# Prompt attention: query tiles of a head in the order 0, 7, 1, 6, 2, 5, 3, 4

## The chip, the cores and the metric

The kernel runs on one core of a Trainium2 chip. The metric is the device time of one execution in microseconds (us). The core's engines are TensorE (PE; its weight loads are shown apart as PEld), VectorE (DVE), ScalarE (ACT), GpSimd (POOL) and the DMA queues, here mostly fed by SyncE (SP). They run side by side and meet only at semaphores.

## The reference, cut to what matters

A two-layer decoder trunk: one gated-DeltaNet layer and one sparse-attention (NSA) layer, each followed by a SwiGLU feed-forward net. It is run for a prompt of 1024 rows and for 8 short samples. The change lies in the attention of the prompt in the NSA layer. For each head and each query tile of 128 rows:

```
s_c = q . kc ; p_c = masked_softmax(s_c) ; o_c = p_c @ vc        # 63 compressed blocks
s_s = q . ks ; p_s = masked_softmax(s_s) ; o_s = p_s @ vs        # selected blocks
s_w = q . kw ; p_w = masked_softmax(s_w) ; o_w = p_w @ vw        # window of 512 rows
o   = g0 * o_c + g1 * o_s + g2 * o_w
```

With 1024 rows there are 16 blocks of 64 and the top 16 of them are selected, so the selected branch is plain causal attention over all rows up to the query's own.

## The kernel before

The stage `prompt_attention` treats the 16 heads as 8 pairs `t` (one head of each of the two key groups `g`; "head" means such a pair below). The 1024 query rows are 8 tiles `i` of 128. A head is 17 steps: one step `c` (compressed branch of all 8 tiles of a head), and for each tile a step `s` (causal branch) and a step `w` (window branch). A step of tile `i` has `count(k)` key blocks of 128: `i + 1` for `s`, and `min(i + 1, 5)` for `w`. So widths run from 128 to 1024 columns for `s` and from 128 to 640 for `w`. I write s7 for the step `s` of tile 7, and s7 has 8 blocks.

The list `steps` sets the order on every engine. It goes tile 0 to tile 7, with the next head's `c` put between s2 and w2. Before, the order in a head is s0 w0 s1 w1 s2 c w2 s3 w3 s4 w4 s5 w5 s6 w6 s7 w7.

All engines walk that list in a software pipeline that is written out by hand:

- **PE**, at iteration k: the scores of step k (`scores`, L2577, with bf16 mask matmuls L2567 and L2569 ahead of them), then the products with V of step k-4 (`products_of`, L2621), then the transposes of the probabilities of step k-3 (`turns_of`, L2603, and for `w` one product L2606 of the compressed branch).
- **DVE**: the row maxima of step k (`maxima`, L2659 for `s` and `w`; four operations at L2655 and L2656 for `c`), the coefficients of step k-1 (L2677, L2678; for `c` L2669 to L2674), and then the copies out of PSUM (`keep`, L2692) of the step k-3.
- **ACT**: the exponentials of step k (L2721), the scaling of one half of a `w` step (L2729), the finished output tile of step k-4 (`output`, L2750), and its share of the copies (L2743).
- **POOL**: the scaling of the probabilities of each step by the coefficients (L2775, two instructions for `s`, one for `w`; L2770 for `c`).

Three rules set who waits:

- Scores go to two PSUM banks for each group. A step of more than 4 blocks takes both, a narrower one takes one (`held`), and a bank is free when the exponentials of the step that used it last are done (`bank_free`). For a wide step that means the exponentials of the step just ahead, and so it does for a narrow step right behind a wide one.
- The transposes of a step go in groups of 4 to 3 PSUM banks in turn. A group may start when the group three before it was copied out. Copies go in turn to DVE ("v") and ACT ("a"), by the list `keeper`.
- `turns_of(k)` waits until POOL has scaled step k. `products_of(k)` waits for the copies, and for an `s` step also for the output tile before it (`od`).

Of the kernel before, what the change touches and what calls it, by code (L numbers as in the profile page):

```python
# [21 lines left out]
HG = 8  # L22
# [109 lines left out]
def take(c, cols):  # L132

    a = c.work[:, c.at:c.at + cols]
    c.at += cols
    assert c.at <= c.W, c.at
    return a
# [29 lines left out]
def sems(nc, ctx, c, *names):  # L167
    c.n += 1
    new = [nc.alloc_semaphore(f"{n}_{c.n}") for n in names]
    c.open_sems += new  # L170
    return new
# [2266 lines left out]
def prompt_attention(c, a):  # L2438
# [2 lines left out]
    c.at = a.free  # L2441
    QT = TP // P
    BF16 = mybir.dt.bfloat16
    steps = [(0, "c", None)]
    for t in range(HG):
        for i in range(QT):
            steps.append((t, "s", i))
            if i == 2 and t + 1 < HG:
                steps.append((t + 1, "c", None))
            steps.append((t, "w", i))  # L2450
    NK = len(steps)
# [3 lines left out]
    pts = [dead[:, n * 512:(n + 1) * 512] for n in range(RING)]  # L2455
    low = [a.rows[:, n, 2 * P:3 * P].bitcast(BF16) for n in range(4)]
    ident_low, causal_low, far_low = low[0][:, 0:P], low[0][:, P:2 * P], low[1][:, 0:P]
    cmp_low = [low[2 + x][:, 0:4 * NCMP] for x in range(2)]
    probs = {"s": [[take(c, TP) for g in range(2)] for _ in range(2)], "w": [[take(c, 5 * P) for g in range(2)] for _ in range(2)]}
# [7 lines left out]
    def first_block(i):  # L2467
        return max(0, i - 4)

    def count(k):  # L2470
        t, kind, i = steps[k]
        return i + 1 if kind == "s" else i + 1 - first_block(i)

    def buf(k, g):
        return probs[steps[k][1]][steps[k][2] % 2][g]

    def slot(k):
        return 2 * (steps[k][2] % 2) + (steps[k][1] == "w")

    def groups(k):  # L2480

# [17 lines left out]
    def scores_at(k, g):  # L2499
        return c.ps[:, 1024 * g + 512 * held[k][0]:1024 * (g + 1)]  # L2500
# [27 lines left out]
    with ExitStack() as ctx:  # L2528
        low_ready, sc0, sc1, mx0, mx1, ex0, ex1, cst, cf, scaled, wscaled, tr, kv, ka, multiplied, od = sems(
            nc, ctx, c, "masks_ready", "scores0_done", "scores1_done", "maxima0_ready", "maxima1_ready", "probs0_ready", "probs1_ready",  # L2530
            "chain", "coefficients", "probs_scaled", "window_probs1_scaled", "group_turned", "group_kept_vector", "group_kept_scalar",
            "group_multiplied", "output_kept")
        sc, mx, ex = (sc0, sc1), (mx0, mx1), (ex0, ex1)

        with nc.Block() as block:
            @block.tensor
            def _(pe):
                def bank_free(k, g):
                    for m in freed_by[k]:
                        if steps[m][1] == "c":  # L2540
                            pe.wait_ge(mx[g], m + 1)
                        else:
                            pe.wait_ge(ex[g], m + 1)

                def scores(k):
                    t, kind, i = steps[k]
                    if kind == "c":
                        for g in range(2):
                            bank_free(k, g)
                            for x in range(2):  # L2550
                                pe.matmul(scores_at(k, g)[:, x * 4 * NCMP:(x + 1) * 4 * NCMP], ident_low, cmp_low[x], start=(x == 0), stop=False,
                                          skip_group_check=True)
                        pe.nop(nofuse=True)
                        for i in range(QT):
                            for g in range(2):
                                r = slice(g * DH, (g + 1) * DH)
                                mm = pe.matmul(scores_at(k, g)[:, i * NCMP:(i + 1) * NCMP],
                                               a.qTf[r, t * NT + i * P:t * NT + (i + 1) * P], a.kc[r, 0:NCMP], start=False, stop=True,
                                               skip_group_check=True)
                                if i == QT - 1:  # L2560
                                    mm.then_inc(sc[g], 1)
                        return
                    w0 = 0 if kind == "s" else first_block(i)
                    n = count(k)
                    for g in range(2):
                        bank_free(k, g)
                        pe.matmul(scores_at(k, g)[:, (n - 1) * P:n * P], ident_low, causal_low, start=True, stop=False, skip_group_check=True)  # L2567
                        if kind == "w" and i >= 4:
                            pe.matmul(scores_at(k, g)[:, 0:P], ident_low, far_low, start=True, stop=False, skip_group_check=True)  # L2569
                    pe.nop(nofuse=True)  # L2570
                    tile = 2 if kind == "s" else 4
                    for o in range(0, n * P, 512):
                        m = min(512, n * P - o)
                        masked = o + m == n * P or (kind == "w" and i >= 4)
                        for g in range(2):
                            r = slice(g * DH, (g + 1) * DH)
                            mm = pe.matmul(scores_at(k, g)[:, o:o + m], a.qTf[r, t * NT + i * P:t * NT + (i + 1) * P],  # L2577
                                           a.kvT[r, tile, w0 * P + o:w0 * P + o + m], start=not masked, stop=True, skip_group_check=True)
                            if o + m == n * P:
                                mm.then_inc(sc[g], 1)  # L2580

                def group_kept(k, x):
                    if keeper[k, x] == "v":
                        pe.wait_ge(kv, kept_count[k, x])
                    else:
                        pe.wait_ge(ka, kept_count[k, x])

                def turns_of(k):

                    t, kind, i = steps[k]  # L2590
                    pe.wait_ge(scaled, k + 1)
                    if kind == "w":
                        pe.wait_ge(wscaled, scaled_by_scalar[k])
                        if i == 0:
                            for x in range(2):
                                group_kept(step_of_c[t], x)
                    pe.nop(nofuse=True)
                    for x, gr in enumerate(groups(k)):
                        if order[k, x] >= 3:
                            group_kept(*by_order[order[k, x] - 3])  # L2600
                        for m, (n, g) in enumerate(gr):
                            src = pc[:, n, :] if kind == "c" else buf(k, g)[:, n * P:(n + 1) * P]
                            mm = pe.transpose(turn_bank(k, x)[:, m * P:(m + 1) * P], src, const(c, "ident"))  # L2603
                        mm.then_inc(tr, 1)
                    if kind == "w":
                        pe.matmul(bank(c, 7)[:, 0:P], a.vcp, pcts[t % 2][:, i, :], start=False, stop=False, skip_group_check=True)  # L2606

                def products_of(k):
                    t, kind, i = steps[k]
                    if kind == "c":  # L2610
                        return
                    if kind == "s" and t * QT + i:
                        pe.wait_ge(od, t * QT + i)
                    w0 = 0 if kind == "s" else first_block(i)
                    col = 3 if kind == "s" else 5
                    for x, gr in enumerate(groups(k)):
                        group_kept(k, x)
                        pe.nop(nofuse=True)
                        for m, (n, g) in enumerate(gr):
                            f = slice(g * DH, (g + 1) * DH)  # L2620
                            mm = pe.matmul(bank(c, 7)[f, 0:P], a.rows[:, w0 + n, col * P + g * DH:col * P + (g + 1) * DH],  # L2621
                                           ring(k, x)[:, m * P:(m + 1) * P], start=(kind == "s" and n == 0),
                                           stop=(kind == "w" and n == count(k) - 1), skip_group_check=True)
                        mm.then_inc(multiplied, 1)

                pe.wait_ge(low_ready, 1)
                for k in range(NK + 4):
                    if k < NK:
                        scores(k)
                    if 4 <= k:  # L2630
                        products_of(k - 4)
                    if 3 <= k < NK + 3:
                        turns_of(k - 3)
# [476 lines left out]
```

## Time and profile before

| | |
|---|---|
| median of 3 runs | 4137.74 us (4132.82 to 4139.6) |
| the profiled execution | 4134.17 us, its span 4132.5 us |
| the stage `prompt_attention` in it | 2494 to 3044 us, 13% of the span |
| PE, DVE, ACT, POOL busy in 2494 to 3046 us | 497, 337, 321, 330 of 552 us |

The stage begins and ends with a barrier of all engines, so it can be read by itself. A busy share says little here, since the matmuls' ends are modelled. What counts is the starts of the PE groups in the timeline, and the idle time in brackets with its releaser.

### The profile page before, as it was taken

How to read it: one execution, taken by the hardware profiler on the slowest of the kernel's cores; microseconds unless marked ns; L12 is line 12 of the kernel's file. 1: busy time of each engine (PE TensorE's matmuls, PEld its weight loads, DVE VectorE, ACT ScalarE, POOL GpSimd, SP SyncE). 2: the span in 40 equal slices, each digit the busy share in tenths (PEclk: the TensorE clock that was granted, in tenths of full speed). 3: DMA queues.
4: the chain of work that ended last, by engine and by line, in shares of the span. 5: the costliest groups of instructions: out<-in, count | busy, mean ns of one | idle time of the engine just before them, and what ended most of it. 6: DMA issues, size and time to landing. Idle time of an engine off the chain costs nothing. (4 is left out here: it accounts for less than half of the span.)

```text
span 4132.5 us, 54798 instructions
## 1 busy us (share of the span) xinstructions
PE 3846.9 (93%) x20281; PEld 2939.8 (71%) x20281; DVE 1790.2 (43%) x3009; ACT 925.5 (22%) x2096; POOL 1176.0 (28%) x997
## 2 busy tenths in 40 slices
PE   8998998988799999999999888898979999999999
PEld 5666666666577888878866656666657688888887
DVE  4665446655452111136630125666645411111766
ACT  3233332333110000000000004556641100000001
POOL 0211112111142333324310004656643233332433
PEclk9999999999799999999999799999999999999999
DMA  4111111110222111123301130000023111111422
GB/s 146 32 37 37 27 34 34 37 37 16 79 76 74 41 41 41 41 86 101 96 23 36 71 91 1 1 2 1 1 74 103 62 41 41 41 41 46 133 84 79
DMA packets 321583, 215.03 MB, mean 52 GB/s; under 512 B 28395, under 2 KB 313188, under 8 KB 319780
## 3 DMA queue, kind: packets, MB, share of 16 engines
q1 hardware_dynamic: 315732, 206.07, 17.0%
q0 software_dynamic: 2048, 5.25, 0.4%
q10 hardware_dynamic: 3650, 1.64, 0.2%
q8 instruction: 100, 1.64, 0.2%
q14 instruction: 53, 0.43, 0.0%
HBM read 187.08 MB, written 29.91 MB: 53 GB/s over the span
## 5 line engine op out<-in xcount | busy, mean ns | idle before, releaser
L773 PE MATMUL ps<-xT,work 128*128 128x272 f32 x2688 | 644.6, 393 | 0.0
L773 PEld LDWEIGHTS ps<-xT,work 128*128 128x128 f32 x2688 | 511.7, 190 | 105.8
L1269 PE MATMUL ps<-xn,work 128*128 128x363 f32 (+1 forms) x1536 | 550.1, 477 | 6.8 <-issue 6.7
L773 PE MATMUL ps<-xn,work 128*128 128x272 f32 x2016 | 490.5, 393 | 3.9 <-DVE work L844 3.9
L773 PEld LDWEIGHTS ps<-xn,work 128*128 128x128 f32 x2016 | 383.0, 190 | 83.9 <-issue 5.1
L387 PE MATMUL ps<-work 128*128 128x272 f32 x1676 | 400.3, 395 | 11.0 <-PEq L741 4.2
L387 PEld LDWEIGHTS ps<-work 128*128 128x128 f32 x1676 | 319.0, 191 | 81.8 <-issue 15.2
L2775 POOL TENSOR_SCALAR work<-work 128x640 f32<-128x640 f32 (+4 forms) x192 | 313.6, 1643 | 196.5 <-DVE work L2678 196.2
L1269 PEld LDWEIGHTS ps<-xn,work 128*128 128x128 f32 x1536 | 261.3, 192 | 102.6 <-issue 18.2
L646 POOL TENSOR_TENSOR xT<-xT,work 128x272 f32<-128x272 f32 x96 | 198.5, 2080 | 266.0 <-DVE work L512 166.9
L1963 POOL TENSOR_TENSOR xT<-xT,consts 128x512 f32<-128x512 f32 x96 | 133.6, 1404 | 454.6 <-DVEq L1793 384.7
L2659 DVE TENSOR_REDUCE work<-ps 128x1 f32<-128x640 f32 (+7 forms) x256 | 169.0, 701 | 134.4 <-PE ps L2577 134.1
L2721 ACT ACTIVATE work<-ps,work 128x640 f32<-128x640 f32 (+7 forms) x256 | 177.2, 697 | 174.9 <-DVE work L2659 174.5
L887 POOL TENSOR_TENSOR work<-work 128x272 f32 (+1 forms) x84 | 63.7, 758 | 462.2 <-DVE work L858 462.2
L187 PE MATMUL ps<-xn,work 128*128 128x363 f32 (+1 forms) x576 | 175.8, 467 | 0.0
L643 POOL TENSOR_TENSOR work<-work 128x272 f32<-128x272 f32 x112 | 113.9, 1017 | 205.8 <-ACT work L625 98.4
L818 ACT ACTIVATE work<-ps 128x272 f32<-128x272 f32 x84 | 33.4, 397 | 583.8 <-PE ps L773 583.8
L2621 PEld LDWEIGHTS ps<-work 128*64 128x64 f32 x2112 | 113.9, 137 | 65.8 <-issue 59.5
L2621 PE MATMUL ps<-work 128*64 128x128 f32 x2112 | 144.8, 280 | 16.7 <-DVE work L2692 12.6
L2603 PE MATMUL ps<-consts,work 128*128 128x128 f32 x1120 | 155.9, 283 | 2.4 <-POOL work L2770 2.1
L187 PEld LDWEIGHTS ps<-xn,work 128*128 128x128 f32 x576 | 109.0, 189 | 66.6
L387 PE MATMUL ps<-xn 128*128 128x272 f32 x660 | 156.1, 392 | 0.0
(409 smaller groups left out, 5602.2 us busy)
## 6 DMA issues: line engine op xcount, KB each, us to landing
work<-in_ffn_w_in_dram SPq DMA_DIRECT2D x88, 512.0 KB, 5.1
xn<-in_ffn_w_out_dram SPq DMA_DIRECT2D x46, 704.0 KB, 4.7
work<-in_gdn_w_in_dram SPq DMA_DIRECT2D x32, 512.0 KB, 4.2
work<-in_ffn_w_out_dram SPq DMA_DIRECT2D x18, 704.0 KB, 4.7
ffn_parked_residual<-xT SPq DMA_DIRECT2D x2, 4352.0 KB, 13.7
work<-in_gdn_w_out_dram SPq DMA_DIRECT2D x32, 256.0 KB, 2.9
work<-in_nsa_w_out_dram SPq DMA_DIRECT2D x64, 128.0 KB, 2.9
xT<-ffn_parked_residual SPq DMA_DIRECT2D x4, 1632.0 KB, 9.2
```

Of the source, the lines that this page charges most:

```text
L187: mm = pe.matmul(a, w[:, k, :], rhs[:, k, o:o + n], start=(k == 0), stop=(k == nk - 1))
L387: mm = pe.matmul(acc(n, a), w[:, k, :], t[:, k, :], start=(first and k == 0), stop=(k == hk - 1), skip_group_check=True)
L643: pool.tensor_tensor(p.ssq[:, t], p.ssq[:, t], p.sq[:, t], ALU.add).then_inc(added, 1)
L646: pool.tensor_tensor(x(n, row, half), x(n, row, half), pu, ALU.add).then_inc(pa, 1)
L773: ins = pe.matmul(acc(a, n), w[:, k, :], t[:, k, a * SUB:(a + 1) * SUB], start=(first and k == 0), stop=(k == HK - 1), skip_group_check=True)
L1269: mm = pe.matmul(unit_acc(u, m), w[j % 2][:, k, :], c.xn[:, k, o:o + cnt], start=(k == 0), stop=(k == KD - 1))
L1963: pool.tensor_tensor(grp(ml, g), grp(lt, g), mask(f"mt{LEVELS[l]}", g), ALU.mult).then_inc(mlr[gi], 1)
L2603: mm = pe.transpose(turn_bank(k, x)[:, m * P:(m + 1) * P], src, const(c, "ident"))
L2621: mm = pe.matmul(bank(c, 7)[f, 0:P], a.rows[:, w0 + n, col * P + g * DH:col * P + (g + 1) * DH], ring(k, x)[:, m * P:(m + 1) * P], start=( ...
L2659: dve.tensor_reduce(nmax[slot(k)][:, g:g + 1], scores_at(k, g)[:, 0:count(k) * P], AX.X, ALU.max, negate=True).then_inc(mx[g], 1)
L2721: act.activation(buf(k, g)[:, 0:n], scores_at(k, g)[:, 0:n], ACT.Exp, bias=nmax[slot(k)][:, g:g + 1], accum_out=rsum[slot(k)][:, g:g + 1]) ...
L2775: ins = pool.tensor_scalar(buf(k, g)[:, 0:n], buf(k, g)[:, 0:n], coef[slot(k)][:, g:g + 1], None, ALU.mult)
```

## The change

The tiles of a head are taken in the order 0, 7, 1, 6, 2, 5, 3, 4, for both `s` and `w`. `place[i]` is the position of a tile in that order. It takes over the parts that `i` had as a running number: which of the two probability buffers and which slot of coefficients is used, and how many output tiles must be kept. The next head's `c` stays in the third place, which is now tile 1. The order in a head becomes s0 w0 s7 w7 s1 c w1 s6 w6 s2 w2 s5 w5 s3 w3 s4 w4.

```diff
+    turn_of = [0, QT - 1, 1, QT - 2, 2, QT - 3, 3, QT - 4]
+    place = {i: n for n, i in enumerate(turn_of)}
     steps = [(0, "c", None)]
     for t in range(HG):
-        for i in range(QT):
+        for i in turn_of:
             steps.append((t, "s", i))
-            if i == 2 and t + 1 < HG:
+            if place[i] == 2 and t + 1 < HG:
                 steps.append((t + 1, "c", None))
             steps.append((t, "w", i))
...
     def buf(k, g):
-        return probs[steps[k][1]][steps[k][2] % 2][g]
+        return probs[steps[k][1]][place[steps[k][2]] % 2][g]
     def slot(k):
-        return 2 * (steps[k][2] % 2) + (steps[k][1] == "w")
+        return 2 * (place[steps[k][2]] % 2) + (steps[k][1] == "w")
...
-                        if i == 0:
+                        if place[i] == 0:
...
-                    if kind == "s" and t * QT + i:
-                        pe.wait_ge(od, t * QT + i)
+                    if kind == "s" and t * QT + place[i]:
+                        pe.wait_ge(od, t * QT + place[i])
```

The first place to look at is PE around the scores of `c` (the line numbers after the change are 3 higher). Before, in the first head, after the scores of `c` come the products of w0, the transposes of s1, the scores of w2, and the products of s1:

```order
L2551 MATMUL ps<-work 128x252 x4
L2557 MATMUL ps<-work 128x63 x16
L2621 MATMUL ps<-work 64x128 x2
L2603 MATMUL ps<-consts,work 128x128 x4
L2567 MATMUL ps<-work 128x128 x2
L2577 MATMUL ps<-work 128x384 x2
L2621 MATMUL ps<-work 64x128 x4
L2603 MATMUL ps<-consts,work 128x128 x4
L2606 MATMUL ps<-work 128x128
```

After the change the same place reads:

```order
L2554 MATMUL ps<-work 128x252 x4
L2560 MATMUL ps<-work 128x63 x16
L2624 MATMUL ps<-work 64x128 x2
L2606 MATMUL ps<-consts,work 128x128 x16
L2570 MATMUL ps<-work 128x128 x2
L2580 MATMUL ps<-work 128x256 x2
L2624 MATMUL ps<-work 64x128 x16
L2606 MATMUL ps<-consts,work 128x128 x10
L2609 MATMUL ps<-work 128x128
```

The transposes right behind the scores of `c` are now the 16 of s7 (four groups) in place of the 4 of s1 (one group), and the products behind them are s7's.

The second place is DVE at the same point. Before, from the maxima of `c` on, with the coefficients of s2, the copy of s1's only group, and the maxima of w2:

```order
L2655 TENSOR_REDUCE work<-ps 128x8
L2656 TENSOR_TENSOR work<-ps,work 128x8x63
L2655 TENSOR_REDUCE work<-ps 128x8
L2656 TENSOR_TENSOR work<-ps,work 128x8x63
L2677 RECIPROCAL work<-work 128x2
L2678 TENSOR_TENSOR work<-work 128x2
L2692 COPY work<-ps 128x512
L2659 TENSOR_REDUCE work<-ps 128x1 x2
```

After the change:

```order
L2658 TENSOR_REDUCE work<-ps 128x8
L2659 TENSOR_TENSOR work<-ps,work 128x8x63
L2658 TENSOR_REDUCE work<-ps 128x8
L2659 TENSOR_TENSOR work<-ps,work 128x8x63
L2680 RECIPROCAL work<-work 128x2
L2681 TENSOR_TENSOR work<-work 128x2
L2695 COPY work<-ps 128x512 x2
L2662 TENSOR_REDUCE work<-ps 128x1 x2
```

Behind the maxima of `c` and the coefficients of s1 now stand two copies, the first and the third group of s7. The other two of its four groups are ACT's.

## Rows read from the trace of the kernel before

**Rows 1.** The page: the span and the busy time of the engines.
```profile
span 4132.5 us, 54798 instructions
PE 3846.9 (93%) x20281; PEld 2939.8 (71%) x20281; DVE 1790.2 (43%) x3009; ACT 925.5 (22%) x2096; POOL 1176.0 (28%) x997
```

**Rows 2.** Waits in 2494 to 3046 us: total us, times, longest.
```profile
ACT work L2721 <- DVE work L2659: 174.5, 123, 2.8
PE ps L2567 <- ACT work L2721: 30.4, 57, 0.8
PE ps L2621 <- DVE work L2692: 12.6, 7, 1.8
```

**Rows 3.** Timeline, PE, scores of w4 to scores of s5: start us, us, count.
```profile
2735.82 1.35 PE L2577 MATMUL ps<-work 64*128 64x512 f32 x8
2737.10 0.88 PE L2621 MATMUL ps<-work 128*64 128x128 f32 x12
2737.90 1.10 PE L2603 MATMUL ps<-consts,work 128*128 128x128 f32 x8
2739.00 0.23 PE L2567 MATMUL ps<-work 128*128 128x128 bf16 x1
2739.78 0.23 PE L2567 MATMUL ps<-work 128*128 128x128 bf16 x1 [0.55 <-ACT work L2721]
```

**Rows 4.** Timeline, DVE and ACT, the same step w4.
```profile
2737.20 1.56 DVE L2659 TENSOR_REDUCE work<-ps 128x1 f32<-128x640 f32 x2 [1.74 <-PE ps L2577]
2738.06 0.79 ACT L2721 ACTIVATE work<-ps,work 128x640 f32<-128x640 f32 x1 [1.63 <-DVE work L2659]
```

**Rows 5.** Groups by form in the stage: count, busy us, mean ns.
```profile
L2775 POOL TENSOR_SCALAR work<-work 128x640 f32<-128x640 f32 x48 | 90.2, 1883 | 37.4 <-DVE work L2678 37.4
L2721 ACT ACTIVATE work<-ps,work 128x1024 f32<-128x1024 f32 x16 | 17.8, 1114 | 22.7 <-DVE work L2659 22.7
L2659 DVE TENSOR_REDUCE work<-ps 128x1 f32<-128x1024 f32 x16 | 18.8, 1219 | 10.8 <-PE ps L2577 10.8
```

**Rows 6.** Timeline, PE: products of s1 behind the scores of w2, six heads.
```profile
2520.05 0.66 PE L2621 MATMUL ps<-work 128*64 128x128 f32 x8 [1.79 <-DVE work L2692]
2586.50 0.73 PE L2621 MATMUL ps<-work 128*64 128x128 f32 x8 [1.80 <-DVE work L2692]
2790.32 0.66 PE L2621 MATMUL ps<-work 128*64 128x128 f32 x8 [1.80 <-DVE work L2692]
2791.84 2.08 PE L2577 MATMUL ps<-work 64*128 64x512 f32 x4
2858.20 0.66 PE L2621 MATMUL ps<-work 128*64 128x128 f32 x8 [1.79 <-DVE work L2692]
2859.71 1.13 PE L2577 MATMUL ps<-work 64*128 64x512 f32 x4
2924.65 0.95 PE L2621 MATMUL ps<-work 128*64 128x128 f32 x8 [1.80 <-DVE work L2692]
```

**Rows 7.** Timeline, DVE from the maxima of a `c` to the copy.
```profile
2718.69 0.68 DVE L2655 TENSOR_REDUCE work<-ps 128x8 f32<-128x504 f32 x1 [2.04 <-PE ps L2557]
2721.31 0.15 DVE L2677 RECIPROCAL work<-work 128x2 f32<-128x2 f32 x1
2721.57 0.69 DVE L2692 COPY work<-ps 128x512 f32<-128x512 f32 x1
```

**Rows 8.** Timeline, POOL and DVE, one operation at L2678 inside s7's scaling, one inside w7's.
```profile
2699.42 5.66 POOL L2775 TENSOR_SCALAR work<-work 128x1024 f32<-128x1024 f32 x2 [2.56 <-DVE work L2678]
2701.68 0.16 DVE L2678 TENSOR_TENSOR work<-work 128x2 f32<-128x2 f32 x1
2705.07 3.04 POOL L2775 TENSOR_SCALAR work<-work 128x640 f32<-128x640 f32 x3
2705.36 0.50 DVE L2678 TENSOR_TENSOR work<-work 128x2 f32<-128x2 f32 x1
```

**Rows 9.** Timeline, PE: first scores, wait for POOL, last products of the stage.
```profile
2495.77 1.02 PE L2551 MATMUL ps<-work 128*128 128x252 bf16 x4 [3.16 <-DVE work L2701]
2508.11 1.94 PE L2603 MATMUL ps<-consts,work 128*128 128x128 f32 x8 [2.12 <-POOL work L2770]
3042.26 1.38 PE L2621 MATMUL ps<-work 128*64 128x128 f32 x20
```

## The prediction

> **What bounds the kernel now.** I read the page first: PE is busy 93% of the 4132.5 us span [rows 1]. The change touches one stage between two barriers, so only that stage's length can move. The view of waits for the stage shows two kinds of PE stall [rows 2]. PE waits for ACT's exponentials 57 times, and for a DVE copy 7 times, up to 1.8 us each. The timeline shows what these are.
>
> The first is a ring. The scores of w4 end at 2737.10, DVE takes the maxima from 2737.20, ACT the exponentials from 2738.06, and the second mask of s5 can only start at 2739.78 [rows 3, 4]. So a step of 5 blocks releases its banks 2.68 us after its scores end: 0.10 to the first maximum, 0.86 for it and the hop, twice 0.78 for the exponentials, 0.16 for the hop back. With the mean lengths of the other widths (1.22 and 1.11 us at 1024 columns [rows 5], in even steps between) the release is 3.0 us for 6 blocks, 3.4 for 7, 3.8 for 8, and 2.3, 2.0, 1.6, 1.3 for 4 down to 1. In that time PE has products and transposes of older steps; if they are shorter, it stands.
>
> The second is the `c` step. Its maxima hold DVE from 2718.69 to 2721.31, and the copy that s1's products need stands behind them and starts at 2721.57 [rows 7]. PE loses 1.8 us in each of the seven heads with a `c` [rows 6].
>
> A third cost follows it. In five of the seven heads the granted clock falls to the lower level (1.2 GHz) after this stall: four 512-column scores then take 2.08 us, against 1.13 where it stayed at 2.4 GHz [rows 6]. The same point recurs after 66.45 us without a fall (2520.05 to 2586.50, 2858.20 to 2924.65) and 67.9 us with one (2790.32 to 2858.20) [rows 6]. So a clean head is 66.45 us and a fall costs 1.48 us.
>
> **The change, step by step.** It adds and removes no instruction. Only which work stands behind which scores changes. Of PE I use starts of groups: products of n blocks take 0.15 + 0.22n us (three blocks 0.80, 2737.10 to 2737.90 [rows 3]), transposes 0.06 + 0.22n (four blocks 1.10 when the mask behind them is free [rows 3], 0.93 to the next start elsewhere), plus 0.22 for `w`. Scores take 0.63, 0.84, 1.05, 1.26 us for 1 to 4 blocks, then 1.5 (s4), 1.6 (wide `w`), 1.7, 1.9, 2.1 (s5 to s7), and 2.46 for `c`. That sums to 58.75 us of PE work in a head in either order. Before, the idle remainder is 7.7 us: 1.8 at the copy and 5.9 in seven release waits.
>
> In the new order I walk the 17 steps from end of scores to end of next scores, each the longer of the PE work and the release, plus the next scores:
>
> w4 to s0 3.20, to w0 2.81, to s7 4.32, to w7 5.28, to s1 3.42, to c 3.33, to w1 5.08, to s6 5.20, to w6 4.89, to s2 3.63, to w2 1.77, to s5 5.14, to w5 4.65, to s3 3.84, to w3 3.00, to s4 3.77, to w4 4.39. The sum is 67.72 us.
>
> The idle parts in it:
>
> - Release waits: s0 0.40 (w4 releases after 2.68, behind it stand 2.17 of work), w7 1.07 (3.78 against 2.61), s1 1.06, w6 1.55 (3.39 against 1.74: only w7's products and s1's transposes are there), s2 1.06, s3 0.63. Together 5.8, the same as before. Four narrow steps now stand right behind a wide one where one did, and each waits.
> - Behind `c`, 2.03: PE's first 0.37 us are w0's products. Then s7's transposes need POOL, which starts s7 at 1.9 us after the scores of w7 and needs 5.7 (two of 2.84 [rows 8]); that is 0.7 us late. Their fourth group needs the bank of the first, whose copy is DVE's and stands behind the maxima of `c`: 0.10 + 2.62 + 0.26 + 0.69 + 0.11 = 3.8 us after the scores of `c`. That costs another 1.4. It takes the place of the 1.8 before.
> - At w2 to s5, 1.1: 0.3 for w1's copy behind the maxima of s2, and 0.8 because POOL begins s6 (5.0 us) only 2.0 after the scores of w6 while the steps between are short.
> - All others 0.1.
>
> So a clean head goes from 66.45 to 67.72, +1.27. POOL's work is unchanged, some 41 us of a head, and its lateness at s0, w0, s1, w2, s5 is hidden by at least 0.5 us; if a `c` wait vanished, s7's 0.7 would stay.
>
> **The ends of the stage.** The first head begins at 2495.77 on the lower clock [rows 9]. Before, the transposes of `c` wait for POOL until 2508.11 [rows 9]. Now the scores of s7 come ahead of it, at the lower clock, from about 2507.0 (w0's exponentials) to 2511.0 or so; w7's release 3.8 later; its scores end at 2516.4. That is 15.6 us into my head, so its zero is 2500.8 and the first head ends at 2568.5. Six heads of 67.72 give 2974.8. The eighth has no `c`: s7's transposes follow s1 at once, and the walk gives 62.4, so 3037.2. After the last scores PE drains w5, s3, w3, s4, w4. In this each waits for its copies in turn, 12.0 us, and the last products end at 3049.2. Before they end at 3042.26 + 1.38 = 3043.6 [rows 9]. That is +5.6 with no fall of the clock in the new order, against five falls before (7.4 us).
>
> **The clock.** Before, no stall of 0.8 us or less was followed by a fall, while five of seven of 1.8 were. Now the longest unbroken ones are 1.6 and 1.4, the latter with 0.7 close ahead. The bounds are none (0) and one in each of the seven heads (7 x 1.48 = 10.4). I take one, 1.5, since the single stalls are nearer to, but under, the 1.8.
>
> The sum against the profiled execution is 4134.17 + 5.6 + 1.5 = 4141.3. That execution lies 3.6 below the median of the runs, so on the median it is 4137.74 + 7.1, about 4145 us. It is 0.17% slower, and 0.2% (8.3 us) is about what a measurement of this kernel can tell from no change.
>
> **A rule that speaks against this change.** POOL's scaling and DVE's small product at L2678 now overlap more often: by my walk six such products in a head fall inside an `s` or `w` scaling. The row shows that one took 0.16 us, 2.26 us into a POOL instruction, and one 0.50 us, 0.29 us into another [rows 8]. By the rows this costs nothing: the one case like the second (coefficients of w6, 0.3 us into s6's second instruction) delays w1's copy by 0.4, and POOL is awaited 0.8 anyway.
>
> The Trainium skill, page "SBUF — State Buffer", section "Who interferes with whom", says a DVE instruction with two SBUF inputs contends with a GpSimd instruction that reads SBUF, and the later one is blocked for the whole of the other. By that rule the forecast would be the fourth rival's.
>
> **The rivals.**
> - *The clock falls in most heads.* The stalls behind `c` (0.7 and 1.4, with 0.9 us of transposes between) act like the 1.8 before. With 1.5 to 10.4 us more: seven falls give 4134.17 + 5.6 + 10.4 = 4150.2, on the median 4153.7. It decides from two falls on (8.6 us). For it: the two add to 2.1, more than 1.8. Against it: they are broken up.
> - *POOL or the first head costs more than my walk.* 0.3 us a head more is 2.4 us; it ends with the case above, over 8.3.
> - *The alternation fills the waits.* If a narrow step behind a wide one did not wait for its exponentials, the waits of s1, s2 and s3 (2.75 us) would go: 8 x 2.75 = 22 us less, 4134.17 + 7.1 - 22 = 4119, on the median 4123. The code speaks against: both banks belong to the wide step.
> - *DVE's small product stands behind the whole POOL instruction.* Then coefficients of w4 run to the end of s4's second instruction (+0.6 us at the copy of w3), those of w6 to the end of s6's (+1.4 at w1's copy), those of w5 +0.4: 2.4 a head, 19 us, so about 4164 on the median. The 0.16 us row is against it.
>
> **How the numbers follow.** Chances: my forecast, within 0.2%, 0.50; more falls of the clock or more lateness, 0.36; the DVE product, 0.08; the filled waits, 0.06. Slower by over 0.2% is 0.44, faster 0.06. The likeliest case alone spans 4140 to 4146. The range over all cases runs from 4135 (my walk 0.5 us a head too long, 4 us, and no fall, with the runs' own spread) to 4158, which takes in seven falls at 4153.7 and some lateness.
>
> **What would show it.** Equal points of the second to seventh heads lie 67.7 us apart, or 1.5 more where the clock fell. The transposes of s7 wait about 0.7 us for POOL and, before their last four, 1.4 for a DVE copy; the 1.8 at s1's products is gone. PE waits about 1.0 for ACT ahead of s1 and s2, and 1.5 ahead of w6. The last products end near 3049 to 3051. L2678 stays at 0.16 us in most cases. It is wrong if the heads are shorter than 67, if DVE's product takes over 1 us, or if the time moved outside the stage.

## The result, and the profile after

The changed kernel takes 4150.45 us (median of 6 runs, 4147.01 to 4154.6), before 4138.43 (6 runs, 4132.82 to 4139.74). The ratio over all runs is 1.0032, with a 95% interval of 1.0019 to 1.0045 (the two medians alone give 1.0029). It is slower by 12.0 us, clear of the noise. The forecast was 4145 and within 0.2%. The time lies inside the stated range, but the ratio lies beyond 0.2%, though the lower end of its interval just touches that line.

The page of the changed kernel, against [rows 1]:

```profile
span 4146.9 us, 54846 instructions
PE 3850.8 (93%) x20281; PEld 2940.7 (71%) x20281; DVE 1796.9 (43%) x3009; ACT 927.3 (22%) x2096; POOL 1175.2 (28%) x997
```

Every engine has the same number of these instructions. DVE is busy 6.7 us longer; its small products at L2681 take 33.4 us in all in place of 24.7, which the section on the experiments explains. The waits in the stage of the changed kernel, against [rows 2] (total us, times, longest; the line numbers are 3 higher than before):

```profile
ACT work L2724 <- DVE work L2662: 180.5, 126, 5.4
PE ps L2570 <- ACT work L2724: 37.7, 70, 2.5
PE ps L2606 <- DVE work L2695: 7.5, 7, 1.2
PE ps L2606 <- POOL work L2778: 6.7, 15, 1.2
PE ps L2624 <- DVE work L2695: 5.7, 9, 0.8
```

PE now waits for ACT 70 times in place of 57. The 12.6 us at the products of s1 (L2621 before) are gone. In their place 7.5 us stand at the transposes of s7, behind `c`. Most of the 5.7 us at the products is another wait, at the products of w1 behind the maxima of s2, and 6.7 us for POOL stand beside both. The timeline of PE in the second head of the changed kernel shows the place behind `c`, against [rows 6]:

```profile
2593.99 0.59 PE L2554 MATMUL ps<-work 128*128 128x252 bf16 x4
2594.51 2.00 PE L2560 MATMUL ps<-work 64*128 64x63 f32 x32
2596.44 0.44 PE L2624 MATMUL ps<-work 128*64 128x128 f32 x4
2597.48 1.50 PE L2606 MATMUL ps<-consts,work 128*128 128x128 f32 x12 [0.60 <-POOL work L2778]
2600.18 0.66 PE L2606 MATMUL ps<-consts,work 128*128 128x128 f32 x4 [1.20 <-DVE work L2695]
...
2661.88 0.59 PE L2554 MATMUL ps<-work 128*128 128x252 bf16 x4
```

Both waits of the walk are there. Twelve of s7's transposes come 0.60 late because of POOL, and the last four wait 1.20 for the copy on DVE. `c` begins again after 67.89 us, and so on in every later head (five periods, 2593.99 to 2933.48, are 67.90 each). Before, a head took 66.45 with the clock high and 67.9 after a fall. The place of w1's products in the same head:

```profile
2617.84 0.66 PE L2624 MATMUL ps<-work 128*64 128x128 f32 x8 [0.76 <-DVE work L2695]
2618.75 1.83 PE L2606 MATMUL ps<-consts,work 128*128 128x128 f32 x14 [0.25 <-POOL work L2778]
```

The stage runs from 2497.63 to 3056.17, 558.54 us, against 547.87 before (2495.77 to 3043.64). So 10.7 of the 14.4 us between the two traces' spans lie in the stage. Of the rest, 1.9 lie ahead of it, where both kernels have the same instructions. The stage's first matmul starts between 2495.77 and 2502.95 us in the ten traces of this case. That scatter of 7.2 us is about as large as the spread of the runs (7.6 for the changed kernel).

The first head is where most of it was lost. Timeline of PE from the scores of s7 on, changed kernel:

```profile
2507.43 0.61 PE L2570 MATMUL ps<-work 128*128 128x128 bf16 x2 [2.49 <-ACT work L2724]
2507.98 3.78 PE L2580 MATMUL ps<-work 64*128 64x512 f32 x8
2511.69 1.53 PE L2606 MATMUL ps<-consts,work 128*128 128x128 f32 x8
2514.31 0.23 PE L2570 MATMUL ps<-work 128*128 128x128 bf16 x1 [1.09 <-ACT work L2724]
...
2515.44 0.23 PE L2570 MATMUL ps<-work 128*128 128x128 bf16 x1 [0.84 <-ACT work L2724]
...
2515.66 2.17 PE L2580 MATMUL ps<-work 64*128 64x512 f32 x8
...
2519.65 0.29 PE L2570 MATMUL ps<-work 128*128 128x128 bf16 x1 [1.21 <-ACT work L2724]
...
2524.30 3.68 PE L2560 MATMUL ps<-work 64*128 64x63 f32 x32
```

The scores of w7 (the row at 2515.66) take 2.17 us where the same eight records take 1.35 in the next head, and those of `c` 3.68 against 2.00. The granted clock had risen at about 2513. It is at its lower level of 1.2 GHz again from about 2516 to 2533, after PE had stood 1.09 and 0.84 us. These two stretches show it (busy us of PE, PEld, DVE, ACT and POOL, then the granted clock, where 1.00 is 2.4 GHz):

```profile
2513.00:2516.00 3.00, 1.06 (x9) 0.53 (x8) 1.98 (x5) 2.95 (x6) 0.60 (x1) 1.00 0.00 0
2516.00:2533.00 17.00, 15.02 (x84) 10.60 (x80) 7.98 (x17) 6.04 (x16) 9.35 (x5) 0.50 0.00 1
```

From the end of s7's scores to the end of w4's the first head takes 62.36 us (2511.69 to 2574.05), the second 57.54 (2584.41 to 2641.95). The difference is 4.8 us; how much of it is the clock, the filled waits below show.

### The profile page after: what moved, and what is told of

Its sections match the earlier page's. It is cut to its first block and busy times, and to the rows that moved or that the text cites. A ratio compares the mean times of both kernels' runs of the same rounds, so it can differ in the third digit from the quotient of the medians.

```text
span 4146.9 us, 54846 instructions
## 1 busy us (share of the span) xinstructions
PE 3850.8 (93%) x20281; PEld 2940.7 (71%) x20281; DVE 1796.9 (43%) x3009; ACT 927.3 (22%) x2096; POOL 1175.2 (28%) x997
## 5 line engine op out<-in xcount | busy, mean ns | idle before, releaser
L2778 POOL TENSOR_SCALAR work<-work 128x128 f32<-128x128 f32 (+5 forms) x192 | 312.9, 1644 | 195.0 <-DVE work L2681 195.0
L818 ACT ACTIVATE work<-ps 128x272 f32<-128x272 f32 x84 | 33.4, 398 | 582.6 <-PE ps L773 582.6
L858 DVE TENSOR_TENSOR work<-work,ps 128x272 f32 (+1 forms) x84 | 36.8, 439 | 273.9 <-PE ps L773 273.9
L387 PE MATMUL ps<-work,xn 128*128 128x272 f32 x660 | 154.8, 392 | 0.0
```

The source lines that it names most:

```text
L387: mm = pe.matmul(acc(n, a), w[:, k, :], t[:, k, :], start=(first and k == 0), stop=(k == hk - 1), skip_group_check=True)
L2778: ins = pool.tensor_scalar(buf(k, g)[:, 0:n], buf(k, g)[:, 0:n], coef[slot(k)][:, g:g + 1], None, ALU.mult)
```

## The experiments

All are compared with the kernel before, whose median beside them was 4138.22 or 4138.37 us. "Head" is the distance of one `c` to the next, "stage" the first matmul to the end of the last product, both from the trace.

**The step `c` behind w1, new order.**

```diff
-            if place[i] == 2 and t + 1 < HG:
-                steps.append((t + 1, "c", None))
             steps.append((t, "w", i))
+            if place[i] == 2 and t + 1 < HG:
+                steps.append((t + 1, "c", None))
```

> The new order with the step c put one place later, behind w1, so that behind the scores of c stand w7's transposes (three groups) and not s7's (four). If the copy behind the maxima of c is all that the 1.8 us of stall there are made of, they go and a head takes about 66.1 us in place of 67.90. If POOL is late as well, s7's transposes now come 2.5 us earlier and wait for POOL about 2.3 us in one piece, the copy wait is gone, and a head takes 67.8 to 68.2. I expect the second.

4149.89 us, ratio 1.0026 (1.0015 to 1.0037), stage 557.3. The head is 68.36, 0.16 above the expected 67.8 to 68.2. Timeline of PE in this kernel:

```profile
2591.90 0.44 PE L2624 MATMUL ps<-work 128*64 128x128 f32 x4 [0.94 <-ACT work L2746]
2593.55 2.07 PE L2606 MATMUL ps<-consts,work 128*128 128x128 f32 x16 [1.21 <-POOL work L2778]
...
2615.15 1.97 PE L2606 MATMUL ps<-consts,work 128*128 128x128 f32 x14 [0.87 <-POOL work L2778]
```

The wait for the copy at the transposes of s7 is gone and the one for POOL has doubled to 1.21. It isn't 2.3 in one piece: 0.94 of it was taken up just ahead by a copy on ACT. So the copy behind `c` and POOL's lateness lie one behind the other.

**POOL relieved.** POOL scales one group of each causal step. The other half of the causal probabilities stays unscaled, so the attention that this kernel gives isn't the reference's; its times show only what POOL's work costs.

```diff
-                        for g in range(2 if kind == "s" else 1):
+                        for g in range(1):
```

> The new order with POOL scaling only one of the two groups of each causal step (the other half of the causal probabilities stays unscaled), so that POOL's time for s7 falls from 5.7 to 2.8 us. If POOL's lateness and the copy behind the maxima of c are two waits in a row on one path, the 0.60 us wait for POOL ahead of s7's transposes goes and the copy wait behind them grows from 1.20 to about 1.8, so nothing is won there; at w1 the 0.25 for POOL goes and the copy wait of 0.76 falls by up to 0.4; a head takes 67.2 to 67.6 us. If POOL's lateness adds fully, the copy wait stays at 1.20 and a head takes 67.0 or less.

4147.1 us, ratio 1.0027 (1.0015 to 1.0039), stage 557.6. In this kernel's timeline the same place reads:

```profile
2598.06 0.66 PE L2606 MATMUL ps<-consts,work 128*128 128x128 f32 x4 [1.84 <-DVE work L2695]
...
2615.27 0.66 PE L2624 MATMUL ps<-work 128*64 128x128 f32 x8 [0.31 <-DVE work L2695]
```

0.60 and 1.20 have become 1.84 in one piece, as expected, and the wait at w1's products fell from 0.76 to 0.31. A head with the clock high is 67.48. But only every second one is: the starts of `c` are 67.48, 69.15, 67.47, 69.10 and 67.48 us apart. The granted clock fell behind four of the seven waits of 1.84, as it had before behind five of seven of 1.8. A fall costs some 1.6, so the 0.42 won per head is more than lost in every second one.

**Both: `c` behind w1, POOL relieved.** The two edits above together; here too half of the causal probabilities stays unscaled.

> The step c behind w1 and POOL scaling one group of each causal step (the other half of the causal probabilities stays unscaled). With c there, 1.21 us of waiting for POOL stand ahead of s7's transposes and 0.87 ahead of s6's. If POOL is what eats the gain of moving c, both go, and a head falls from 68.36 to 66.3 us or less. If not, it stays near 68.

4138.72 us, ratio 1.0007 (0.9997 to 1.0016), stage 549.3. The head is 67.10, 1.26 less than with POOL's full work, and no wait for POOL of 0.5 us or more is left in the stage. The expected 66.3 was not reached. The 0.94 for ACT's copy stays, and a new 0.59 stands at s6's last transposes. So POOL's work ate 1.3 of the gain of moving `c`. The two waits for ACT's copies are the largest new ones beside it; that they ate the rest was not tried.

**The first head in the old order.** `turn_of` becomes a list for each head, 0 to 7 in head 0.

```diff
+    turn_of = [list(range(QT)) if t == 0 else [0, QT - 1, 1, QT - 2, 2, QT - 3, 3, QT - 4] for t in range(HG)]
```

> The first head in the old order, the other seven in the new one. In the new order the first head ran 4.8 us longer than a later one because of the low clock. If that belongs to the order in the first head, the stage takes about 550 us in place of 558.5 (heads two to seven still 67.9 apart). If the low clock only moves to a later head, about 555. If the first head is no part of it, 558.

4141.19 us, ratio 1.0009 (1.0 to 1.0019), stage 550.0. The later heads are still 67.90 apart. So of the 10.7 us that the stage lost, 8.5 belong to one head of eight. The other seven cost only 2.2 together. They are longer than a clean head before (67.90 against 66.45), but the five falls that cost the kernel before 1.48 each are gone.

**The first head's waits filled.** Repeated transposes write the same values to the same place.

```diff
+                        for again in range({(0, "c", None): 3, (0, "s", 0): 9}.get(steps[k], 1)):
```

> The new order; in the first head alone the transposes of c are done three times over and those of s0 nine times, each into the same place with the same values, so that PE works through the two release waits there. PE does 32 transposes more. If the first head is long because the clock fell in these waits, it now keeps 2.4 GHz and the stage shortens by 3 to 5 us, from 558.5 to about 554 to 555. If the release waits alone make it long, it stays at 558.5 or gets longer.

4145.14 us, ratio 1.0019 (1.001 to 1.0028), stage 555.3, 3.3 less with 32 transposes more. Timeline of PE in this kernel:

```profile
2514.14 3.21 PE L2607 MATMUL ps<-consts,work 128*128 128x128 f32 x24
...
2518.10 1.35 PE L2580 MATMUL ps<-work 64*128 64x512 f32 x8
2519.38 2.18 PE L2607 MATMUL ps<-consts,work 128*128 128x128 f32 x18
...
2523.72 0.59 PE L2554 MATMUL ps<-work 128*128 128x252 bf16 x4
2524.24 2.00 PE L2560 MATMUL ps<-work 64*128 64x63 f32 x32
```

The scores of w7 take 1.35 and not 2.17, those of `c` 2.00 and not 3.68. The `c` that stands in the second head starts 91.60 us after the stage began, against 96.36: the 4.8 us of the clock. In exchange the stretch from the last `c` to the end is 1.5 longer (124.18 against 122.69): in the last head eight score matmuls take 2.08 where they took 1.77, a fall of the clock again, behind waits of 0.94 and 1.21 that the changed kernel has there too (0.94 and 1.20), without a fall. The release of w7's banks is unchanged: its scores start 3.96 us after the end of s7's, against 3.97. So 4.8 of the 8.5 us that the first head lost are the clock's. The other 3.7 (91.60 against 87.85 with the first head in the old order) are the order's own.

**DVE's product with one SBUF input.**

```diff
-                        dve.tensor_tensor(coef[slot(k)], rc[slot(k)], gates_of(t, i, 1 if kind == "s" else 2), ALU.mult).then_inc(cf, 1)
+                        gg = gates_of(t, i, 1 if kind == "s" else 2)
+                        for g in range(2):
+                            ins = dve.tensor_scalar(coef[slot(k)][:, g:g + 1], gg[:, g:g + 1], rc[slot(k)][:, g:g + 1], None, ALU.mult)
+                        ins.then_inc(cf, 1)
```

> The new order, with DVE's product of the coefficients (two SBUF inputs) written as two tensor_scalar instructions of one column each (one SBUF input and a scalar operand). If the 0.62 to 0.73 us that three of these products take in a head come from the second SBUF input meeting POOL's reads, they fall to 0.16 or less, the 0.76 us wait at w1's products falls to about 0.4, and a head takes 67.5 us. If they come from something else, single ones of 0.5 us and more stay and a head takes 67.9 or a little more.

4154.72 us, ratio 1.004 (1.0024 to 1.0055), heads 68.1 to 68.5. First the two-input product (L2681) in the timeline of the changed kernel, once with POOL idle and once behind the start of a scaling on POOL:

```profile
2613.32 0.16 DVE L2681 TENSOR_TENSOR work<-work 128x2 f32<-128x2 f32 x1
...
2613.58 5.02 POOL L2778 TENSOR_SCALAR work<-work 128x896 f32<-128x896 f32 x2 [3.41 <-DVE work L2681]
...
2616.47 0.62 DVE L2681 TENSOR_TENSOR work<-work 128x2 f32<-128x2 f32 x1
```

The two instructions of the POOL row take 2.51 us each, so the second begins at about 2616.09. The product that starts 0.38 behind it takes 0.62 in place of 0.16, and ends 1.0 after that start, long before POOL's end at 2618.60. All 256 of the one-input form in the experiment (minimum, median, maximum in ns):

```profile
L2683 DVE TENSOR_SCALAR work<-work x256: 201/209/216, 2512.4 to 3056.5; 128x1 f32<-128x1 f32 x128
```

None of the 256 is held up, though some start only 0.03 to 0.35 us behind the start of a scaling, so the second SBUF input is the cause. The wait at w1's products fell to 0.47, near the expected 0.4, but the expected head of 67.5 was missed. It doesn't pay: two instructions take longer than one unheld product in every step, POOL starts later each time, and its waits grew from 0.60 to 0.77 at s7 and from 0.25 to 0.71 at s6.

The two longer heads (68.5 in place of 68.1) hold something else that matters below. In both the clock fell behind `c`, at 2603.3 and 2808.1, just behind the 0.77 for POOL, and no longer wait stands in the 5 us ahead of it. The sixteen transposes of s7 then run on without the usual wait for the copy:

```profile
2603.14 3.75 PE L2606 MATMUL ps<-consts,work 128*128 128x128 f32 x16 [0.77 <-POOL work L2781]
```

**The old order with `c` behind w7.**

```diff
-            if i == 2 and t + 1 < HG:
-                steps.append((t + 1, "c", None))
             steps.append((t, "w", i))
+            if i == QT - 1 and t + 1 < HG:
+                steps.append((t + 1, "c", None))
```

> The old order with c put behind w7. My walk of the 17 steps gives 64.4 us a head against 66.45 without a fall of the clock before: behind the scores of c stand 3.7 us of PE work, and the copy is ready after 3.8. The 1.8 us stall goes, and with it the falls of the clock (five in the trace of before, 7.4 us). Stage about 525 to 530 us in place of 548, time about 4116 us. The rival, that the maxima of c cost the same wherever they stand, gives 66.45 a head and no change.

4124.59 us, ratio 0.9963 (0.995 to 0.9977), stage 534.8: faster than both kernels. The starts of `c` in this kernel:

```profile
2565.21 0.59 PE L2551 MATMUL ps<-work 128*128 128x252 bf16 x4
2630.86 0.59 PE L2551 MATMUL ps<-work 128*128 128x252 bf16 x4
2696.49 0.59 PE L2551 MATMUL ps<-work 128*128 128x252 bf16 x4
```

Every head is 65.64, with no wait of 1.8 and no fall of the clock in any. So the maxima of `c` do cost less where wide steps stand behind them. Of the 13.1 us that the stage won, 7.4 are the five falls and 5.7 the seven heads shorter by 0.81. The expected 4116 us and a stage of 525 to 530 were missed: the walk had 64.4 a head and left out waits for ACT's copies, which stand behind exponentials and a scaling (0.77, 0.51 and 0.32).

**The same with the copies dealt the other way round.**

```diff
-            keeper[k, x] = "va"[len(by_order) % 2]
+            keeper[k, x] = "av"[len(by_order) % 2]
```

> The old order with c behind w7, and the copies dealt out the other way round, first ACT and then DVE. With c behind w7 PE still waits for copies of ACT in the narrow steps, 0.77, 0.51 and 0.32 us a head, since they stand behind exponentials and scaling. If the dealing is the cause, DVE now has those copies, and a head goes from 65.64 to about 64.5. If the copies of DVE are as late (they stand behind maxima), it stays at 65.5 to 66.

4136.86 us, ratio 0.9999 (0.9989 to 1.0008), stage 544.6, heads 67.18. The expected 64.5 was missed, and in the wrong direction. Timeline of PE in this kernel:

```profile
2629.20 0.44 PE L2603 MATMUL ps<-consts,work 128*128 128x128 f32 x2 [0.56 <-ACT work L2743]
...
2636.74 1.31 PE L2621 MATMUL ps<-work 128*64 128x128 f32 x20 [1.06 <-ACT work L2743]
```

Now w6's products right behind `c` wait 1.06 for a copy that ACT holds. Dealing the copies the other way round costs 1.5 us a head: it moves the late copy to another step.

## Why the prediction was right or wrong

**What bounds the stage** held: the ring of scores, maxima and exponentials, and the copy behind the maxima of `c`.

**The walk of a head** held. 67.72 was said and 67.90 measured. Of its 17 intervals (starts of PE groups in the second head) none is off by more than 0.1 or so: `c` to w1 is 5.07 (5.08 said), s7 to w7 5.24 (5.28), w2 to s5 5.03 (5.14). Within w2 to s5 the parts were shared out wrongly. The wait for the copy is 0.76 and not 0.3, and that for POOL 0.25 and not 0.8. PE came later to POOL by what it had waited for the copy, so the sum of the two was right.

**The wait behind `c`** held: 0.60 and 1.20 in the brackets, 0.67 and 1.36 counted from start to start, for the said 0.7 and 1.4. By the sum the copy is ready 3.8 us after the scores of `c` whether PE has waited for POOL or not, so the two are pieces of one path. Relieving POOL showed it.

**The ends of the stage** failed in one term. The eighth head (62.6 for 62.4) and the drain (12.1 for 12.0) were right. The first head, from the stage's start to the end of w4's scores, took 76.4 us and was given 72.7. The sum let the clock rise once and stay high; it fell again at w7's scores, after the two release waits ahead of them. That is the step that failed, a term put at nothing: 4.8 us of low clock in the first head. The filled waits show it. The miss is 3.7 and not 4.8, since s7's scores ended 1.2 sooner than was said.

How long the low stretch lasts is partly chance. In each of the five traces with the new order in its first head and nothing filled, the clock fell again there, for 6.8 to 17.1 us. The changed kernel's 17.1 is as long as any of them, so in another execution the 4.8 may be less; one trace of each kernel does not show it.

**The clock in the later heads.** One fall was taken; there was none in the second to seventh head of this trace. The wait broken in two pieces did not bring one, and the same wait in one piece did in every second head. But breaking it up is no safeguard: with the one-input product, where the first piece is 0.77, the clock fell right behind that piece in two of six heads. So the argument that single stalls under 1.8 are nearly safe was too strong, though no fall came where it was used.

Together: 5.6 + 1.5 = 7.1 us were said for the stage and 10.7 came. The parts of the difference are 3.7 in the first head, 6 x 0.18 = 1.1 in the walk, 0.2 in the eighth head, 0.1 in the drain, and 1.5 less for the fall that did not come. That last part is luck: it hid 1.5 us of the miss. That the clock is the unknown, and that it decides on which side of 0.2% the result falls, was in the text. Where it would fall was not: the rival had it behind `c` in most heads. The chance of 0.50 for "within 0.2%" stood against 0.44 for "slower", and by the measured ratio the second came.

**The rule on SBUF.** The products of DVE inside a scaling are 0.62 to 0.73 us and come three times a head, where the sum had 0.50 once. At w1's copy the one-input form won 0.29 of the 0.76 us, near the said 0.4, but that cost was not hidden behind POOL as said, since PE waits there for the copy first and then only 0.25 for POOL. The price of the rival, 2.4 us a head, did not come, since none of them waits for the whole POOL instruction.

**The alternation filling the waits** did not come, for the reason given: both banks belong to the wide step. PE waits for exponentials ahead of all of s1, s2 and s3.

## What to carry to other kernels

In a pipeline written out by hand, look at what stands two to four steps behind a step before moving it. An order that alternates long and short steps here put the longest transposes behind the one step that holds DVE for 2.6 us, and each short step inherited the bank wait of the long one. The better change was to move that one step to where long work of other steps covers it (4124.59 us). And add up a stage's first pass by itself: a ring that is still filling has waits that no steady period shows.

## What the runs showed of the hardware

In these traces a DVE instruction with two SBUF inputs is held up by POOL's `tensor_scalar` only if it comes near its start. One that came 2.26 us into a 2.84 us instruction took 0.16 us; one that came 0.29 us into a 1.88 us instruction ended 0.79 us after that began [rows 8]. Behind POOL's `tensor_tensor` (L2770, before) the block did last to the end:

```profile
2522.83 2.02 POOL L2770 TENSOR_TENSOR work<-work 128x504 f32<-128x504 f32 x2 [0.93 <-DVE work L2674]
2524.11 0.76 DVE L2678 TENSOR_TENSOR work<-work 128x2 f32<-128x2 f32 x1
```

POOL ends there at 2524.85, the product at 2524.87. The Trainium skill, page "SBUF — State Buffer", section "SBUF: two separate sides", says that of a GpSimd instruction and a DVE instruction with two SBUF inputs the later one is blocked for the whole instruction. That agrees with these two rows. Behind `tensor_scalar` the measurement differs, and it decides. The same page, section "Who interferes with whom", says that a DVE instruction with at most one SBUF input, outside the modes that use two ports, does not contend with GpSimd. The 256 rows of at most 0.216 us agree.

The clock fell after 1.8 us waits in one piece in five of seven heads before, and in four of seven with POOL relieved. It did not fall in six heads where PE stood 0.60 and 1.20 us with 1.5 us of work between. Yet it fell in two of six heads behind a wait of 0.77. In the first head, just after it had risen, it fell after 1.09 and 0.84 us with two masks between. So the same waits were followed by a fall in some heads and not in others, and these runs do not show what decides.
